# A transformer layer on 8 cores: the MLP's weight panels fetched in pairs of 4 MB

**Trace summary.** How to read it: one execution, slowest core, us unless ns; L and a number is a source line. 1 busy time by engine, 2 the same in 40 slices (tenths; PEclk the granted TensorE clock), 3 DMA queues, 4 the chain that set the end, 5 groups by cost and what they waited for, 6 DMA issues and landing times.

```text
span 228.7 us, 2594 instructions; the slowest of 8 cores (226.0 to 228.7 us)
## 1 busy us (share of the span) xinstructions
PE 194.8 (85%) x1073; PEld 104.5 (46%) x1073; DVE 67.7 (30%) x131; ACT 55.5 (24%) x111; POOL 5.4 (2%) x12
## 2 busy tenths in 40 slices
PE   7899999999599999999999799988655776757581
PEld 7699988998224564465433233322211222112120
DVE  0388589915311287537200220110001000010001
ACT  2586499504101252324311110010100000001001
POOL 1000100010200000000000000000000000000000
PEclk9999999999979999999999999999999999999998
DMA  5999999999999999999999999999999999999961
GB/s 146 292 313 346 326 347 334 320 322 360 348 341 330 347 350 347 335 335 327 315 315 342 351 342 342 348 335 364 332 347 332 335 324 327 354 332 317 306 250 46
DMA packets 10053, 73.32 MB, mean 321 GB/s; under 512 B 1280, under 2 KB 2217, under 8 KB 3642
## 3 DMA queue, kind: packets, MB, share of 16 engines
q1 hardware_dynamic: 9792, 72.98, 94.7%
q10 hardware_dynamic: 250, 0.18, 0.3%
HBM read 72.88 MB, written 0.27 MB: 320 GB/s over the span
## 4 chain that ended last, share of the span: by engine, by line
PE 52%; DMA 43%; DVE 1%; issue 1%; ACTq 0%; ACT 0%; POOLq 0%; DVEq 0%; SPq 0%
DMA ring<-w_down 26%; PE ps L440 23%; DMA ring<-w_q 7%; PE ps L460 5%; PE ps L462 5%; PE ps L461 5%; DMA ring<-w_up 4%; DMA ring<-w_last 3%; DMA hot<-hot 3%; PE ps L504 2%; PE ps L766 2%; PE ps L752 1%; PE ps L454 1%; PE ps L711 1%; PE ps L642 1%
## 5 line engine op out<-in xcount | busy, mean ns | idle before, releaser
L440 PE MATMUL ps<-ring,h2T 128*64 128x512 f32 x128 | 29.9, 599 | 8.2 <-DMA ring<-w_up 7.9
L440 PE MATMUL ps<-ring,own 128*64 128x512 f32 x128 | 31.1, 628 | 2.4 <-DMA ring<-w_q 2.4
L440 PE MATMUL ps<-ring,uT 128*64 128x512 f32 x96 | 23.2, 603 | 10.9 <-DMA ring<-w_down 10.2
L440 PEld LDWEIGHTS ps<-ring,h2T 128*64 128x64 f32 x128 | 8.9, 136 | 26.2 <-issue 22.8
L1293 DVE TENSOR_SCALAR u<-ps,rs 128x512 f32<-128x512 f32 x4 | 3.0, 750 | 56.9 <-PE ps L440 56.9
L1015 ACT ACTIVATE uT<-ps 128x512 f32<-128x512 f32 x4 | 2.4, 597 | 68.0 <-PE ps L825 68.0
L440 PEld LDWEIGHTS ps<-ring,uT 128*64 128x64 f32 x96 | 6.3, 136 | 26.5 <-issue 15.2
L440 PEld LDWEIGHTS ps<-ring,own 128*64 128x64 f32 x128 | 8.8, 142 | 18.8 <-issue 16.3
L1041 DVE TENSOR_TENSOR w_lo<-ring,w_hi 128x1024 fp32r<-128x1024 f32 (+1 forms) x12 | 13.4, 1154 | 5.2 <-ACT w_hi L873 5.2
L873 ACT ACTIVATE w_hi<-ring 128x1024 fp32r<-128x1024 f32 (+1 forms) x12 | 11.5, 998 | 9.1 <-PE ps L462 5.3
L440 PE MATMUL ps<-ring,oT 128*64 128x512 f32 x48 | 11.0, 598 | 0.5 <-issue 0.5
(11 more groups left out here) (223 smaller groups left out, 260.0 us busy)
## 6 DMA issues: line engine op xcount, KB each, us to landing
ring<-w_up SPq DMA_DIRECT2D x16, 1024.0 KB, 28.2
ring<-w_down SPq DMA_DIRECT2D x14, 1024.0 KB, 9.4
ring<-w_gate SPq DMA_DIRECT2D x6, 2048.0 KB, 26.8
ring<-w_o SPq DMA_DIRECT2D x3, 2048.0 KB, 33.5
ring<-w_q SPq DMA_DIRECT2D x2, 2048.0 KB, 19.5
ring<-w_out SPq DMA_DIRECT2D x2, 2048.0 KB, 31.6
ring<-w_mv SPq DMA_DIRECT2D x2, 1024.0 KB, 15.9
xT<-xT SPq DMA_DIRECT2D x2, 1024.0 KB, 20.7
```

The costliest lines, as they stand in the source:

```text
L440: ins = pe.matmul(acc[TOK * half:TOK * half + TOK, :], act_of(k), w[:, k, HALF * half:HALF * half + HALF], start=first and k == 0, stop=la ...
```

**Old kernel.**

| | before |
|---|---|
| time, median of 3 runs | 230.84 us (229.69 to 233.44) |
| the profiled execution: its own time | 230.48 us |
| the profiled execution: span of the slowest core (all cores) | 228.7 us (226.0 to 228.7) |
| TensorE (PE) busy | 194.8 us, 85% |
| DMA | 73.32 MB, mean 321 GB/s |
| mean granted TensorE clock, cores 0 to 7 | 0.988 0.988 0.915 0.918 0.917 0.916 0.858 0.862 |
| what TensorE waited for from 120 us on | w_down 10.2 + 2.7 us, w_up 7.9 us, w_last 0.7 us |

**Reference program.**

```python
h = rms_norm(x, mlp_norm[l])                                   # x: 512 tokens x 1024
x = x + jnp.square(jax.nn.relu(h @ w_up[l])) @ w_down[l]       # w_up: 1024 x 4096, w_down: 4096 x 1024
return rms_norm(x, final_norm)
```

**Patch.** Panels 17 to 30 are fetched as seven pairs. A pair is one transfer of 4 MB in rows of 32 KB into two neighbouring slots, with one semaphore; TensorE waits for it before the first panel of the pair. The pair is issued when the last panels of both slots are done with; the pacing of panels 26 to 30 is gone. The pairs use slots 4 and 5, 0 and 1, 2 and 3 in turn, panel 31 has slot 6 and panel 32 slot 0. Panels 31 and 32 keep their pieces; both halves of 31 now wait for the pair 27 and 28, and the first piece of 32 for the pair 29 and 30. The host lays the weights out to suit.

```diff
-PACED = len(PANELS) - 7
+PAIR_SLOT = (4, 0, 2)
+LAST = len(PANELS) - 2
 def slot(n):
+    if n >= LAST:
+        return (6, 0)[n - LAST]
+    if n >= MLP0:
+        return PAIR_SLOT[(n - MLP0) // 2 % 3] + (n - MLP0) % 2
     return n if n < 2 else (2, 3, 4, 5, 0, 1, 6)[(n - 2) % SLOTS]
...
+def freed(n):
+    return max(m for m in range(n) if slot(m) == slot(n)) + 1
...
         def arrived(n):
+            if n >= MLP0:
+                m = (n - MLP0) // 2
+                return pair_in[m % 3], 16 * (m // 3 + 1)
             return slot_in[slot(n)], 16 * (before(n) + (slot(n) >= SPLIT))
...
-                if n == len(PANELS) - 2:
-                    return (arrived_too(n - 2), arrived(n - 1))[piece]
-                return (arrived_too(n - 2), (last_in[0][0], 16), (last_in[0][0], 16), (last_in[0][1], 16), (last_in[0][1], 16))[piece]
+                if n == LAST:
+                    return arrived(n - 4)
+                return (arrived(n - 2), (last_in[0][0], 16), (last_in[0][0], 16), (last_in[0][1], 16), (last_in[0][1], 16))[piece]
...
+            def load_pair(n):
+                name, at = PANELS[n], PANEL * slot(n)
+                sp.wait_ge(panel_used, max(freed(n), freed(n + 1)))
+                sp.dma_start(ring[:, at:at + 2 * PANEL], a[name[0]][name[1] // 2][:, 0:2 * PANEL]).then_inc(
+                    pair_in[(n - MLP0) // 2 % 3], 16)
...
-            for n in range(8, PACED):
+            for n in range(8, MLP0):
                 load(n)
-            for n in range(PACED, len(PANELS) - 2):
-                sp.wait_ge(*arrived_too(n - 2))
-                load(n, arrived(n - 1))
+            for n in range(MLP0, LAST, 2):
+                load_pair(n)
...
                 for k in ks:
-                    if k == 2 and PANEL_AT[name] >= MLP0:
-                        pe.wait_ge(*arrived_too(PANEL_AT[name]))
                     for half in range(2):
```

More of the change, by code:

```diff
@@ L257, in hybrid_layer @@
         half_in = [sem(f"half_in{n}") for n in range(SLOTS)]
+        pair_in = [sem(f"pair_in{n}") for n in range(3)]
         last_in = [[sem(f"last_in{n}_{k}") for k in range(len(PIECES[n]))] for n in range(2)]
@@ L312, in arrived @@
         def arrived(n):
+            if n >= MLP0:
+                m = (n - MLP0) // 2
+                return pair_in[m % 3], 16 * (m // 3 + 1)
             return slot_in[slot(n)], 16 * (before(n) + (slot(n) >= SPLIT))
-        def arrived_too(n):
-            return half_in[slot(n)], 16 * ([slot(m) for m in range(MLP0, n + 1)].count(slot(n)) + (slot(n) < 2 * SPLIT))
         def whole(name):
@@ L333, in landed_for, with load @@
             def landed_for(n, piece):
-                if n == len(PANELS) - 2:
-                    return (arrived_too(n - 2), arrived(n - 1))[piece]
-                return (arrived_too(n - 2), (last_in[0][0], 16), (last_in[0][0], 16), (last_in[0][1], 16), (last_in[0][1], 16))[piece]
-            def load(n, half_after=None):
+                if n == LAST:
+                    return arrived(n - 4)
+                return (arrived(n - 2), (last_in[0][0], 16), (last_in[0][0], 16), (last_in[0][1], 16), (last_in[0][1], 16))[piece]
+            def load(n):
                 name = PANELS[n]
                 if before(n):
-                    sp.wait_ge(panel_used, max(m for m in range(n) if slot(m) == slot(n)) + 1)
+                    sp.wait_ge(panel_used, freed(n))
                 src = a[name] if isinstance(name, str) else a[name[0]][name[1]]
[L345 to L350, removed]
+                width = WIDTH.get(name, PANEL)
+                sp.dma_start(slot_of(name)[:, 0:width], src[:, 0:width]).then_inc(slot_in[slot(n)], 16)
+            def load_pair(n):
[3 more added lines that the diff above has]
+                    pair_in[(n - MLP0) // 2 % 3], 16)
             middle = GM + KD * M // 2
@@ L384, in _ @@
             sp.wait_ge(panel_used, SPLIT)
-            for n in range(8, PACED):
+            for n in range(8, MLP0):
                 load(n)
-            for n in range(PACED, len(PANELS) - 2):
-                sp.wait_ge(*arrived_too(n - 2))
-                load(n, arrived(n - 1))
+            for n in range(MLP0, LAST, 2):
+                load_pair(n)
             for n in (len(PANELS) - 2, len(PANELS) - 1):
                 name = PANELS[n]
-                sp.wait_ge(panel_used, n - SLOTS + 1)
+                sp.wait_ge(panel_used, freed(n))
                 for piece, (lo, hi, parts) in enumerate(PIECES[n == len(PANELS) - 1]):
                     if n == len(PANELS) - 2:
-                        src = a["w_down"][name[1]][piece][:, 0:HPANEL]
+                        src = a["w_down_6"][piece]
                     else:
@@ L1354, in parted, with joined @@
     return np.ascontiguousarray(w.reshape(*w.shape[:-1], n, -1).swapaxes(-3, -2))
+def joined(w):
+    return np.ascontiguousarray(w.reshape(-1, 2, P, PANEL).swapaxes(1, 2)).reshape(-1, P, 2 * PANEL)
 def spaced(w):
@@ L1389 @@
         "w_out": spaced(panels(i["w_out"][0])),
-        "w_up": spaced(parted(np.concatenate([panels(i["w_up"][0][:, D * n:D * n + D]) for n in range(FF // D)]), 2)),
-        "w_down": spaced(parted(w_down[:-1], 2)), "w_last": parted(w_down[-1, :, 0:3 * D], 3),
+        "w_up": spaced(joined(np.concatenate([panels(i["w_up"][0][:, D * n:D * n + D]) for n in range(FF // D)]))),
+        "w_down": spaced(joined(w_down[:-2])), "w_down_6": parted(w_down[-2], 2), "w_last": parted(w_down[-1, :, 0:3 * D], 3),
         "w_last_cols": w_down[-1, :, 3 * D:].reshape(P, 2, 2, HALF // 2).transpose(2, 0, 1, 3).reshape(2, P, HALF),
```

**Effect.** The edit cost 6.4% of the run time.

| | before | after |
|---|---|---|
| time, median of 7 runs each | 230.94 us (229.69 to 233.44) | 245.32 us (244.07 to 246.56) |
| ratio, 95% interval | | 1.0643 (1.0599 to 1.0687), slower |
| the profiled execution: its own time, span of the slowest core | 230.48 us, 228.7 us | 244.07 us, 242.3 us |
| PE busy, mean GB/s on that core | 194.8 us, 321 | 223.4 us, 303 |
| spans of cores 0 to 7 in the profiled execution | 226.0 to 228.7 | 241.4 240.8 232.6 233.5 241.0 240.8 240.5 242.3 |

A forecast was written before the change was run, and what follows sets the result against it. The prediction took the MLP to wait for weights, with DMA engines 99% busy. The slow-clock core's +6 us tail, less its 1.5 us lead, grows the span by about 4.6 us; sum 230.8 + 4.7 = 235.5 us, range 231.5 to 239.5.

The forecast's parts named there:

- The slots come free early enough, each pair is issued well before the queue runs dry, no hole in the transfers: DMA issue of the MLP's weight pairs: ring slots free early enough, queue never runs dry, no hole in the transfers expected.
- TensorE's start moves from half a panel to a pair; 1.3 us at full clock, 6 us at 0.81: End of the MLP: four panels instead of two and a half left after the last pair lands; +1.3 us, +6 at 0.81.
- Idle time before each pair lowers the clock, up to 1.8 us: TensorE before each pair: idling some 4 us, then running at a lowered clock, adds up to 1.8 us on the last pair.
- Longer rows bring little, since the rate is already that of the stage: Weight transfers in the MLP: longer rows bring little, as the rate is already that of the whole stage; no size given.
- An unpaced queue could save one, drifting parts could cost one: Weight transfers: a 4 MB transfer landing later as its sixteen parts drift could add 1 us, an unpaced queue save one.

**Why the prediction was wrong.**

**Main cause.** Of the 14.4 us some 7 to 9 are two holes in the DMA queue ahead of the MLP. A pair may be issued only when both its slots are free: the first after panel 12 instead of after panels 10 and 11, the second after panel 14 instead of 12 and 13. On the slowest core, whose granted clock was 0.81 from 20 us on, TensorE was done with these panels at 125.8 and about 141.5 us, after the queue had run dry near 122 and 140 us. That core lacks 9.3 us of transfer at 340 GB/s between 120 and 145 us, and its last pair was there at 219.2 us instead of the 210.4 us of the forecast. Up to 2 us of that is the low clock's own: a core at 0.81 whose transfers had no hole came to the last pair at 212.1 us. Two more readings say the same. With late issue alone, in small transfers and with early arrival, the kernel took 230.5 to 232.3 us where the clock stayed high and 238.4 to 240.5 us where two cores stood at 0.86 to 0.87, clocks at which the kernel before took 230.3 us. With TensorE made 14 us late on purpose at full clock, the kernel before lost 0.4% and the changed kernel 5.8%. The rest of the 14.4 us is the coarse arrival, 5 us by itself.

**"The slots come free early enough, each pair is issued well before the queue runs dry, no hole in the transfers": this step failed.** It held only for cores at full clock. In the kernel before, core 7 stood at 0.81 from about 65 us and met the first pair's condition at 118.1 us, with the queue due to be empty near 122: 4 us of slack where the single panel, issued at 101.5, had 20. Those numbers were in the trace, and "well before" was said without subtracting them on the slowest clock. The lower clock from 20 us on made TensorE 7.7 us later still (125.84 against 118.09). Inside the one profiled execution the cores show it: core 2, at 1.00 up to 140 us, issued its first pair at 109.5 us and has no hole and a span of 232.6 us; core 7 has 242.3 us. It isn't the low clock alone: with single panels and only TensorE's start held back to the whole pair, a core at 0.81 from 20 us on freed the same panel at 127.4 us and moved at least 329 GB/s in every 5 us from 120 to 145 us.

**"TensorE's start moves from half a panel to a pair; 1.3 us at full clock, 6 us at 0.81": the mechanism was right.** The prediction had the last pair complete at 210.4 us and, at 0.81, four panels of 17.7 us behind it, until 228 us. Measured on core 7: 219.2 us, then 17.9 us, until 237.0 us. The tail is as forecast, and the whole miss of 9 us is the later landing. With TensorE on time the changed kernel's matmuls were done at 223.6 us on a core at full clock (predicted 224.8) and at 229.0 us on one at 0.81 (predicted 228). The coarse arrival alone took 5 us more (1.021), the whole change with TensorE on time 5.2 us; the forecast was 4.7. That these agree so closely is in part luck: the forecast took its 0.81 from cores that already stood there in the kernel before, while on the chips that gave 5 and 5.2 us the cores stood at 1.00 before the MLP and fell to 0.81 in it.

**"Idle time before each pair lowers the clock, up to 1.8 us": right in size, not on every core.** With TensorE on time, after waits of 3.1 to 5.4 us, the first panel of the last pair took 5.1 to 5.8 us on five of the eight cores of the changed kernel; on the other three it took the usual 3.65 or 4.43 us. What was not foreseen is that cores at 1.00 up to 120 us end the MLP at 0.81: with pairs in other slots, on a chip where the kernel before ended at 1.00 on all cores, four of eight did.

**"Longer rows bring little, since the rate is already that of the stage": right.** From 150 to 200 us the eight cores moved 334 to 344 GB/s each in 8 KB rows and 328 to 347 in 32 KB rows.

**"An unpaced queue could save one, drifting parts could cost one": neither is seen.** Without pacing and with the old transfers, and TensorE on time, the kernel took 1.0024 of before. With the 4 MB transfers and TensorE on time, the last pair was there at 208.9 to 210.0 us on the eight cores.

Open: why six to eight of the cores stood at 0.81 to 0.86 in every one of the seven executions of the changed kernel on the chip of the main comparison, in the profiled one from 20 us on, ahead of any changed instruction. On another chip two of four executions of it had such cores, and six of twelve with late issue alone had a pair at 0.86 to 0.87, while of 17 executions of the kernel before one had a core below 0.90. Whether the change draws the clock down or the chips had come to it by then is not shown; of the kernel before on the main chip there is one record of clocks, with 0.81 from 65 or 130 us on six cores and 228.7 us all the same. What is shown is that a lateness which the kernel before absorbs within 1% (14 us of added work at full clock, or a clock of 0.83 to 0.87 on two or four cores) costs the changed issue 7 to 9 us. Both at once cost the kernel before 14 us too, in the one execution that had both.

**What to carry to other kernels.**

The issue condition of a prefetch (a load started ahead of its use) is a deadline: note, for each transfer, when its slot comes free and when the queue would run dry, on the core whose engine is latest, and keep more than the spread between cores in between. Pairing slots moves the deadline by one or two panels for every transfer, and costs nothing in a run where the consumer is early, so test such a change with the consumer made late on purpose. At the end of a stream the size of the last unit that must arrive whole decides how much work is left behind the data (here 4 MB instead of 1 MB cost 5 us); keep it fine there, whatever the size in the middle.

**What the runs showed of the hardware.**

- The granted clock of TensorE takes a third value beside 1.00 (2.4 GHz) and 0.50 (1.2 GHz, on core 0 of the kernel before from 64 to 66 us, after 2.35 us of idle time): 0.81, at which a panel takes 4.43 us instead of 3.65. The Trainium skill, "TensorE: Matmul & The Clock Gate", section "Seeing it yourself", names a current limiter that takes a die to 13/16 of its clock; the value agrees. The section also says that it takes the whole die, and that does not agree: in the changed kernel's trace cores 0 and 1 stood at 0.81 and cores 2 and 3 of the same die at 1.00 between 40 and 120 us.
- The kernel before had mean clocks of 0.98 to 1.00 on nearly all cores of two chips and 0.86 to 0.99 in its first profile, with times of 230.5 to 232.8 us: a kernel that waits for its transfers hides the clock, until its slack is taken away.
- A transfer of 4 MB in 32 KB rows moved no more per second than four of 1 MB in 8 KB rows: 328 to 347 against 334 to 344 GB/s a core from 150 to 200 us, all eight reading.
